# Common weight tiles stored unit by unit: 256 runs of 4 KB for a tile instead of 128 of 8 KB

**Trace summary.** One profiled execution on the slowest core, in us unless ns is written; L12 is line 12 of the kernel. 1 busy time (PEld: TensorE's weight loads), 2 busy tenths in 40 slices (PEclk: granted clock), 3 DMA queues, 4 the chain that ended last, 5 costly groups with the idle time before them and its releaser, 6 DMA issues.

```text
span 692.7 us, 6887 instructions; the slowest of 8 cores (688.8 to 692.7 us)
## 1 busy us (share of the span) xinstructions
PE 591.5 (85%) x2950; PEld 217.6 (31%) x2950; DVE 113.6 (16%) x193; ACT 78.7 (11%) x149; POOL 145.7 (21%) x203
## 2 busy tenths in 40 slices
PE   0788999998889999999999899997999676666575
PEld 0233333333323354435333356422223222111121
DVE  3010322000121011120000000000846902000000
ACT  1021200002001520030001133200000001000000
POOL 4306007300303003300000020098762230000000
PEclk9999999999999999999999999999999999999999
DMA  8999999999999999999999999999999999999994
GB/s 257 341 344 346 337 319 340 346 343 341 332 333 346 342 347 309 321 342 346 341 343 325 343 346 342 344 319 342 341 339 347 330 339 343 342 345 336 332 342 158
DMA packets 32239, 229.83 MB, mean 332 GB/s; under 512 B 4016, under 2 KB 4160, under 8 KB 4688
## 3 DMA queue, kind: packets, MB, share of 16 engines
q1 hardware_dynamic: 31104, 226.86, 96.4%
q0 software_dynamic: 208, 1.60, 0.7%
q10 hardware_dynamic: 896, 0.93, 0.7%
HBM read 229.10 MB, written 0.27 MB: 331 GB/s over the span
## 4 chain that ended last, share of the span: by engine, by line
DMA 58%; PE 41%; SPq 1%; issue 0%; DVE 0%
DMA raw<-in_stream 55%; PE acc L561 19%; PE acc L587 10%; DMA raw<-in_w_out 3%; PE side L683 2%; PE side L659 2%; PE acc L576 2%; PE acc L565 1%; PE side L698 1%; PE acc L572 1%; PE side L750 0%; SPq L503 0%; PE side L718 0%; PE side L641 0%; PE side L593 0%
## 5 line engine op out<-in xcount | busy, mean ns | idle before, releaser
L561 PE MATMUL acc<-raw,xs_prm 128*64 128x512 f32 x1088 | 263.3, 607 | 37.7 <-DMA raw<-in_stream 31.6
L561 PEld LDWEIGHTS acc<-raw,xs_prm 128*64 128x64 f32 x1088 | 67.1, 137 | 190.7 <-issue 121.7
L587 PE MATMUL acc<-raw,m_cols 128*128 128x512 f32 x128 | 59.1, 604 | 8.5 <-DMA raw<-in_stream 8.5
L587 PE MATMUL acc<-raw,x_own 128*128 128x512 f32 x96 | 48.5, 600 | 3.0 <-DMA raw<-in_stream 3.0
L1370 POOL TENSOR_TENSOR tab<-decay,cosines 128x512 f32<-128x512 f32 x4 | 5.1, 1266 | 153.6 <-PE side L698 126.5
L587 PEld LDWEIGHTS acc<-raw,m_cols 128*128 128x128 f32 x128 | 23.0, 189 | 43.5 <-issue 36.3
L587 PE MATMUL acc<-raw,x_lo 128*128 128x512 f32 x64 | 34.2, 617 | 1.0 <-DMA raw<-in_stream 1.0
L1248 DVE TENSOR_TENSOR_SCAN own_w<-ssm_par,own_z 128x64 f32<-128x64 f32 x64 | 27.3, 498 | 0.3 <-POOL own_z L1451 0.2
L587 PEld LDWEIGHTS acc<-raw,x_own 128*128 128x128 f32 x96 | 17.6, 190 | 28.9 <-issue 23.8
L422 POOL TENSOR_SCALAR stat<-stat 128x2 f32<-128x2 f32 (+2 forms) x5 | 1.0, 196 | 109.0 <-ACT junk L889 46.0
L561 PE MATMUL acc<-raw,h_glu 128*64 128x512 f32 x64 | 15.5, 604 | 9.4 <-DMA raw<-in_stream 9.4
(11 more groups left out here) (281 smaller groups left out, 469.7 us busy)
## 6 DMA issues: line engine op xcount, KB each, us to landing
raw<-in_stream SPq DMA_DIRECT2D x204, 1024.0 KB, 21.5
raw<-in_w_out SPq DMA_DIRECT2D x8, 1024.0 KB, 23.4
mem_rows<-in_mem SPq DMA_DIRECT2D x1, 2048.0 KB, 18.9
x_rest<-in_x_rest_t SPq DMA_DIRECT2D x1, 1536.0 KB, 26.8
bc<-in_ssm_bc POOLq DMA_DIRECT2D x1, 1536.0 KB, 13.6
xs_prm<-in_x_own_t SPq DMA_DIRECT2D x1, 600.0 KB, 7.2
bias<-line_dram ACTq DMA_DIRECT2D x2, 256.0 KB, 8.6
x_res<-in_x_own ACTq DMA_DIRECT2D x1, 256.0 KB, 9.4
```

What stands on the lines that cost most here:

```text
L561: last = pe.matmul(acc[half[h], g.banks[0], :], y[:, i, :], w[h], start=first, stop=final and not g.gate)
L587: last = pe.matmul(acc[:, b, :], a, w[k], start=kt == 0, stop=kt == g.kts - 1)
```

**Starting point.**

| what | before |
|---|---|
| time, median of 3 runs | 710.78 us (708.9 to 712.15) |
| time of the profiled execution | 694.54 us |
| its span on the slowest core (core 3) | 692.7 us |
| spans of the 8 cores | 688.8 to 692.7 us |
| TensorE busy | 591.5 us (85%) |
| VectorE, ScalarE, GpSimd busy | 113.6, 78.7, 145.7 us |
| bytes moved by the core's DMA engines | 229.83 MB, mean 332 GB/s |
| share of the chain that ended last | DMA 58%, TensorE 41% |

**Computes.**

```python
xn = rmsnorm(x, norm_g[l])
memn = rmsnorm(mem, mem_norm_g[l])
(s_u, s_z, c_h, c_b, c_c, c_z, a_q, a_k, a_v, a_z, m_q, m_z) = jnp.split(xn @ w_in[l], split_at, axis=-1)
...
for bi, yb in enumerate((y_ssm, y_conv, y_att, y_mem)):
    gate = jax.nn.sigmoid(xn @ w_merge[l, bi] + b_merge[l, bi])
    merged = merged + gate * (yb @ w_branch[l, bi])
x = x + merged @ w_out[l]
```

**Change tried.** The common tiles are stored in memory as (tile, unit, partition, 1024) instead of (tile, partition, 2 x 1024). The transfer of such a tile reads, for each partition, two runs of 4 KB that lie 512 KB apart, and writes them side by side into the same slot, where the data lie as before. The number of transfers, their bytes, semaphores and waits are the same; so are the 8 tiles of the output projection.

```diff
-    stream = dram("in_stream", (shared, P, UNITS * UC))
+    stream = dram("in_stream", (shared, UNITS, P, UC))
...
-                src = stream[t] if t < shared else w_out[t - shared]
-                sp.dma_start(raw[:, t % RAW, :], src).then_inc(s_raw[t % RAW], 16)
+                slot = raw[:, t % RAW, :]
+                if t < shared:
+                    sp.dma_start(slot.rearrange("p (u n) -> p u n", n=UC), stream[t].rearrange("u p n -> p u n"))\
+                      .then_inc(s_raw[t % RAW], 16)
+                else:
+                    sp.dma_start(slot, w_out[t - shared]).then_inc(s_raw[t % RAW], 16)
...
-    stream = tiles([unit(g, i) for g, i in units[:shared]])
+    stream = np.stack([unit(g, i) for g, i in units[:shared]]).reshape(-1, UNITS, P, UC)
```

**Predicted.** The prediction took the weight stream, at 337 to 340 GB/s, to bound the kernel. It charged 0 to 2 us for 1632 added packets per engine, as their cost mostly overlaps, and forecast 712 us, range 703 to 728 us.

**Effect.** The kernel now needs 2.0% more time.

The change makes the kernel slower: ratio 1.0202, 95% interval 1.0165 to 1.024. Over 20 timings of each, the medians are 708.16 us before (693.89 to 734.18) and 715.9 us after (707.69 to 740.23). In the profiled executions the die whose cores (4 to 7) kept their clock shows the step plainly: the median of its cores was 690.3 us before, and the view of the cores of the changed kernel has 704.4 us.

The account below looks back on a forecast made before the run.

Parts of the forecast that it names:

- the weight stream bounds the kernel: From 20 us on DMA engines are always busy at 337 to 340 GB/s; 204 tiles take 629 of 692.7 us.
- every per cent of its rate: Common tiles' weight stream: each per cent on its rate shifts the end by up to 6 us.
- 1632 packets for each engine: Common tiles' queue: 26112 packets added to 31104, spread over 16 engines, with no byte taken away.
- at most 38 ns of a packet are not bytes: Small queue's packets: 87 ns for 1.04 KB, against 49 ns at the large packets' pace.
- a small queue: Queue of 896 packets averaging 1.04 KB, taken to need 87 ns each, used to bound a packet's own cost.
- 62 us for the bound: Added packets charged in full: 1632 x 38 ns for each engine, giving 773 us.
- a packet's own cost overlaps with the reads of others and mostly vanishes: Added packets on the DMA engines: next to nothing charged, 0 to 2 us.
- a ceiling shared with the other cores: Steady 337 to 340 GB/s in every stretch, read as a limit outside the single packet.
- the likeliest case: Whole kernel: time within 0.5% of before, chance 0.43, with 712 us predicted.
- the slower side: DMA engines themselves the limit, packet cost charged: 773 us in full; slower by over 0.5% had chance 0.35.
- a step of 1 us: Whole kernel: predicted change from 710.78 to 712 us, with 0 to 2 us expected for the added packets.
- the rival that charged a quarter of the bound: Added packets on the DMA engines: a quarter of 62 us charged, giving 726 us; no separate chance given.

**Why the kernel became slower, and where the prediction was right and wrong.**

The main cause: each packet costs its DMA engine about 9 ns beyond its bytes, and in this kernel, whose DMA engines are busy all the time, nearly all of that is added to the time. The change cuts 26112 runs of 8 KB in two, so each of the 16 engines moves 1632 packets more, 1632 x 9 ns = 15 us. In the traces, on a core that kept its clock, the span went from 688.8 to 704.0 us, TensorE's waits for the common tiles rose by 15.1 us, and an undisturbed packet (the median) took 309 ns for 8 KB and 159 ns for 4 KB, so 318 ns for the same bytes. Measured as ratio to the kernel before: 1.0202. Four more kernels isolate it. With runs of 4 KB but side by side in memory: 1.0169. With the changed layout read in order, unit by unit, in two transfers for a tile: 1.0156. With runs of 2 KB, three times as many added packets: 1.0568. With runs of 8 KB placed 544 KB apart: 0.9997. The number of packets decides, and at these distances their place in memory does not. Nor is it that SyncE's issues of the tiles' transfers take longer (1735 ns in the median, where they took 328 ns): with six slots for tiles instead of eight they take 368 ns, and runs of 4 KB are still slower than runs of 8 KB with six slots, by 1.5% in the medians of the profiled cores (713.7 against 703.1 us).

Point by point:

- That the weight stream bounds the kernel, so that every per cent of its rate is worth up to 6 us: right. On the core that kept its clock the rate fell from 339 to 332 GB/s from 300 to 400 us, 2%, and the time rose by 2%; TensorE, 95% busy there before, hid next to nothing of it.
- That the change adds 1632 packets for each engine and takes away no byte: right as a count, and the count is the whole effect that could be found.
- That at most 38 ns of a packet are not bytes: a bound that held, but was four times too large. It came from the mean of a small queue, 87 ns a packet (82 ns by its packets; the share that it was worked out from is rounded), which mixes packets from 4 bytes to 4 KB and holds the time by which disturbed packets exceed the undisturbed. The medians by size give 9 ns. With 9 ns the sum would have been 15 us, against 62 us for the bound.
- That a packet's own cost overlaps with the reads of others and mostly vanishes, so that 0 to 2 us are charged: this step failed; 14 to 15 us were charged. It was argued from a rate that hardly changes from stretch to stretch, taken for a ceiling shared with the other cores. The rate was less steady than the stretches that were looked at: 334 GB/s from 200 to 300 us, and 309 to 347 GB/s in the slices of the page before, its ends left out. And a rate is steady too if every packet takes a fixed time of its own and an excess (the interference) in proportion to its bytes, as here: the mean packet of 8 KB is 384 ns, 75 ns above the undisturbed one; two of 4 KB are 394 ns. The excess did not shrink to make room for the 9 ns: the median span of the cores that kept their clock rose from 690.3 to 704.4 us, so 14 of the 15 us arrived at the end. On another chip the ratios of the two other kernels with runs of 4 KB come to 12 and 11 us of the 15, and that of the kernel with runs of 2 KB to 40 us of 44, so a part may be hidden, but not most of it.
- So the likeliest case (712 us, no change) was wrong, and the slower side was the right mechanism. That the measured 715.9 us lies in the range of 703 to 728 us is luck and does not bear the forecast out: the forecast had a step of 1 us, from 710.78 to 712 us, and the measured step between kernels is 14 us, while the kernel before itself had a median of 708.16 us over 20 runs (fastest 693.89). Lucky too is the rival that charged a quarter of the bound: its 15.5 us are the measured cost, but nothing spoke for a quarter.

The Trainium skill, page "DMA: Bandwidth & Descriptors", section "Why small descriptors are slow (HBM only)", names a fixed overhead of about 3 cycles for each packet on the DMA engine's internal bus, at 32 bytes a cycle. The trace agrees that a fixed part exists, but not with its size: 8 KB take 300 ns beyond it, so three steps of 32 bytes are 3.5 ns, an estimate, where the traces have 9 ns from packets of 2 KB to those of 8 KB; whether the part that the page names is in it, they don't show. The same page, "Where 436 GB/s comes from", puts the limit of 16 engines at 435 GB/s. The undisturbed packets agree: 8192 B / 300 ns x 16 = 437 GB/s, and the 339 GB/s of the kernel before are below it by the 9 ns and the 75 ns of interference in each 8 KB.

What stays open: where the interference comes from (the partner core, the other cores, or the kernel's own traffic), as no run took one of them away. Open too is why the two other kernels with runs of 4 KB (1.0169 side by side, 1.0156 in two transfers) are slightly below 1.0202; their intervals overlap with its interval, so no difference is claimed.

**What to carry to other kernels.**

Where DMA engines are busy all the time, as in this kernel, count packets for each engine, multiply by 9 ns, and add it to the time as an upper estimate (of the 15 us here, 11 to 15 us arrived): of an undisturbed 8 KB packet it is 3%, of a 4 KB packet 6%, of a 2 KB packet 11%. Store data that one transfer brings so that each partition's share is one long run; how far apart those runs lie, side by side or 544 KB apart, did not matter here. And take the cost of a packet from the median of packets of one size, not from the mean of a queue, and do not take a steady rate for a ceiling that hides it.

**What the runs showed of the hardware that was not expected.**

- SyncE's issue of a transfer takes long when many packets are asked for ahead. With 8 tiles ahead and 4 KB runs, 8 x 17 = 136 packets for each engine, the median issue took 1735 ns and the longest 12655 ns; with 6 tiles, 102 packets, 368 ns. With 8 KB runs and 8 tiles, 72 packets, it was 328 ns, and with 2 KB runs and 8 tiles, 264 packets, 2938 ns. That looks like a queue that is full somewhere between 102 and 136 packets for each engine; no run looked for the exact number. Nothing was seen to be lost by it here, as the DMA engines stayed busy.
- The loss per packet is the same at 2 KB, 4 KB and 8 KB (median 84, 159, 309 ns): 9 ns and 75 ns for each 2 KB, a straight line with no step at any of these sizes.
- 544 KB between the runs of neighbouring partitions cost nothing: 339 GB/s from 300 to 400 us, as with runs side by side.
